# Chunked delta rule: squares moved to later rounds, one product moved ahead, waits split by producer

**Profile.** How to read it: one execution, slowest core, us unless ns; L and a number is a source line. 1 busy time by engine, 2 the same in 40 slices (tenths; PEclk the granted TensorE clock), 3 DMA queues, 4 the chain that set the end, 5 groups by cost and what they waited for, 6 DMA issues and landing times.

```text
span 1949.0 us, 36399 instructions
## 1 busy us (share of the span) xinstructions
PE 1857.4 (95%) x14074; PEld 1708.9 (88%) x14074; DVE 986.2 (51%) x1653; ACT 634.8 (33%) x1102; POOL 825.6 (42%) x708
## 2 busy tenths in 40 slices
PE   7999999999989999999999998888989999999997
PEld 6999998899979999999997886555559999999997
DVE  4888645656455523533565344555552552452452
ACT  4432333444324322222232222434342431221222
POOL 4456534323556545654580000000027654553556
PEclk9999999999989999999999999999999999999999
DMA  5222310000573222222222323886753322222221
GB/s 143 55 75 66 85 41 23 1 1 4 149 204 98 81 87 86 78 84 87 66 75 100 125 72 128 294 313 241 293 164 98 109 86 75 88 86 76 87 65 53
DMA packets 244826, 201.75 MB, mean 104 GB/s; under 512 B 7573, under 2 KB 217751, under 8 KB 244481
## 3 DMA queue, kind: packets, MB, share of 16 engines
q1 hardware_dynamic: 235556, 170.48, 29.1%
q10 hardware_dynamic: 9164, 29.80, 4.2%
HBM read 187.72 MB, written 12.53 MB: 103 GB/s over the span
## 4 chain that ended last, share of the span: by engine, by line
PE 79%; DVE 7%; ACT 4%; issue 3%; ACTq 1%; POOL 1%; DMA 1%; SPq 0%; DVEq 0%; POOLq 0%
PE PS L687 76%; PE PS L690 3%; ACT f L1974 2%; DVE f L1381 2%; DVE f L1451 2%; ACT f L1977 1%; ACTq L2340 1%; DMA f<-in_cache_k 1%; DVE f L1378 1%; ACTq L2338 1%; DVE r L1711 0%; DVE f L1594 0%; POOL r L2441 0%; DVE f L1853 0%; DVE r L1397 0%
## 5 line engine op out<-in xcount | busy, mean ns | idle before, releaser
L687 PE MATMUL PS<-r,r 128*128 128x288 f32 (+2 forms) x9168 | 1312.7, 305 | 6.1 <-DVE r L1397 2.8
L687 PEld LDWEIGHTS PS<-r,r 128*128 128x128 f32 x9168 | 1262.4, 188 | 39.7 <-DVE r L1397 3.5
L1381 DVE TENSOR_TENSOR f<-PS,f 128x512 f32<-128x512 f32 (+10 forms) x439 | 210.3, 507 | 478.3 <-PE PS L687 470.0
L2576 POOL TENSOR_TENSOR r<-f,r 128x1024 fp32r<-128x1024 f32 x128 | 312.2, 2442 | 299.0 <-ACT r L1977 298.5
L1977 ACT ACTIVATE r<-f 128x1024 fp32r<-128x1024 f32 (+3 forms) x251 | 236.3, 953 | 445.2 <-PE PS L687 352.7
L687 PE MATMUL PS<-f,f 128*32 128x256 f32 (+13 forms) x2204 | 238.8, 370 | 19.6 <-ACT f L1977 10.0
L687 PEld LDWEIGHTS PS<-f,f 128*32 128x32 f32 (+5 forms) x2204 | 154.2, 147 | 76.7 <-issue 39.7
L2431 POOL TENSOR_TENSOR f<-f 128x1 f32<-128x1 f32 (+4 forms) x133 | 100.5, 756 | 267.4 <-PE PS L687 195.9
L1977 ACT ACTIVATE f<-PS 128x512 f32<-128x512 f32 (+6 forms) x221 | 118.5, 560 | 279.9 <-PE PS L690 155.3
L690 PE MATMUL PS<-f,f 128*128 128x128 f32 (+7 forms) x1190 | 165.3, 281 | 45.4 <-ACT f L1977 18.2
L1974 ACT ACTIVATE f<-f 128x64 f32 (+7 forms) x212 | 99.7, 489 | 322.2 <-DVE f L1758 179.6
(11 more groups left out here) (76 smaller groups left out, 742.2 us busy)
## 6 DMA issues: line engine op xcount, KB each, us to landing
f<-in_f_w_up SPq DMA_DIRECT2D x88, 512.0 KB, 3.9
f<-in_cache_k SPq DMA_DIRECT2D x64, 512.0 KB, 5.1
f<-in_cache_v ACTq DMA_DIRECT2D x56, 512.0 KB, 6.4
f<-in_a_w_in SPq DMA_DIRECT2D x32, 512.0 KB, 4.1
f<-in_f_w_down SPq DMA_DIRECT2D x32, 512.0 KB, 4.2
f<-in_a_w_out SPq DMA_DIRECT2D x16, 512.0 KB, 5.1
f<-in_w_kv SPq DMA_DIRECT2D x8, 1024.0 KB, 5.2
out<-f SPq DMA_DIRECT2D x13, 512.0 KB, 4.1
```

Of the source, the lines that this page charges most:

```text
L687: return nc.tensor.matmul(out, lhsT, rhs, start=start, stop=stop)
L1381: return V.tensor_tensor(out, a, b, op)
L2576: G_.tensor_tensor(upW.lo2[n], upW.raw2[n], upW.hi_f[n], ALU.subtract).then_inc(w_lo, 1)
```

**Timings so far.**

| | before |
|---|---|
| median of three runs | 1953.35 us |
| profiled execution, its own time | 1951.06 us |
| its span | 1949.0 us |
| TensorE busy in the span | 1857.4 us (95%) |
| VectorE busy | 986.2 us (51%) |
| ScalarE busy | 634.8 us (33%) |
| GpSimd busy | 825.6 us (42%) |
| share of the chain that ended last: TensorE | 79% |
| TensorE busy from 375 to 400 us | 21.61 us |
| TensorE busy from 400 to 425 us | 23.87 us |

**Computes.**

```python
def step(S, inp):                     # one chunk, for every head
    qi, ki, vi, gi, bi = inp
    decay = jnp.exp(jnp.where(tril, gi[..., :, None] - gi[..., None, :], -jnp.inf))
    kb = ki * bi[..., None]
    lmat = jnp.where(strict, jnp.einsum('bhid,bhjd->bhij', kb, ki) * decay, 0.0)
    rhs = jnp.concatenate([vi * bi[..., None], kb * jnp.exp(gi)[..., None]], axis=-1)
    sol = lax.linalg.triangular_solve(lmat + eye, rhs, left_side=True, lower=True, unit_diagonal=True)
    u, w = sol[..., :DV], sol[..., DV:]
    v_new = u - jnp.einsum('bhck,bhkv->bhcv', w, S)
    attn = jnp.einsum('bhid,bhjd->bhij', qi, ki) * decay
    o = (jnp.einsum('bhck,bhkv->bhcv', qi * jnp.exp(gi)[..., None], S)
         + jnp.einsum('bhij,bhjv->bhiv', attn, v_new))
    g_last = gi[..., -1]
    S = (S * jnp.exp(g_last)[..., None, None]
         + jnp.einsum('bhck,bhcv->bhkv', ki * jnp.exp(g_last[..., None] - gi)[..., None], v_new))
    return S, o
...
o = rmsnorm(o, o_gain) * jax.nn.silu(z)
y = o.reshape(B, L, A_VD) @ w_out
```

**Change tried.** ScalarE takes the former chunk's sums of squares, until now all eight behind round 2, as four behind round 5 and four behind round 6; the logarithm moves from behind round 4 to round 6, the exponential from 6 to 7. On VectorE `far(0)`, the masked product of group zero, moves ahead of group one's round 4. TensorE's waits at rounds 2, 7 and 11 are split: it starts when the operands of the first products are there and waits for the others' later; two copies count steps of their own for that (rounds 5.8 and 9.5). In chunk 0 the first two turns after round 1 of group zero swap places.

```diff
--- before.py
+++ after.py
@@ -422,8 +422,8 @@
 
 
         R_PE = [0.5, 1, 2, 2.5, 3, 4, 5, 5.5, 6, 7, 8, 8.5, 9, 10, 11, 12, 13]
-        R_DVE = [1, 3, 4, 4.5, 5, 5.5, 6, 7, 8, 9, 10, 11, 12, 13]
-        R_ACT = [1, 2, 4, 5, 5.5, 6, 7, 9, 10, 11]
+        R_DVE = [1, 3, 4, 4.5, 5, 5.5, 6, 7, 8, 9, 9.5, 10, 11, 12, 13]
+        R_ACT = [1, 2, 4, 5, 5.5, 5.8, 6, 7, 9, 10, 11]
         R_POOL = [1, 1.5, 2, 7]
         ROUNDS = 13
 
@@ -444,6 +444,8 @@
                     order.append((r - 1, 1, it))
                 if r == 1 and it:
                     order.append((ROUNDS, 1, it - 1))
+            if it == 0:
+                order[1:3] = order[2:0:-1]
             return order
 
 
@@ -937,7 +939,15 @@
                         for u in range(4):
                             last = tr(bk(1, u), sl(AM_, u))
                         last.then_inc(gpe[g], 1)
-                    if r > 1:
+                    if r == 2:
+                        pe.wait_ge(gdv[g], len(R_DVE) * c + upto(R_DVE, 1))
+                    elif r == 7:
+                        pe.wait_ge(gdv[g], len(R_DVE) * c + upto(R_DVE, 6))
+                        pe.wait_ge(gac[g], len(R_ACT) * c + upto(R_ACT, 5.8))
+                    elif r == 11:
+                        pe.wait_ge(gdv[g], len(R_DVE) * c + upto(R_DVE, 9.5))
+                        pe.wait_ge(gac[g], len(R_ACT) * c + upto(R_ACT, 10))
+                    elif r > 1:
                         before(g, r - 1, c)
                     if r == 2 and c == 0 and g == 0:
                         pe.wait_ge(tr_evac, 1)
@@ -994,7 +1004,7 @@
                     elif r == 7:
                         for u in range(4):
                             mm(bk(0, u), sl(E4, u), sl(PT, u))
-                        pe.wait_ge(gac[g], len(R_ACT) * c + upto(R_ACT, 5.5))
+                        pe.wait_ge(gac[g], len(R_ACT) * c + upto(R_ACT, 6))
                         for u in range(4):
                             last = mm(bk(1, u), sl(E4T, u), sl(E4, u))
                         if sample:
@@ -1036,6 +1046,7 @@
                     elif r == 11:
                         for u in range(4):
                             mm(bk(0, u), sl(N2, u), sl(N2T, u))
+                        pe.wait_ge(gdv[g], len(R_DVE) * c + upto(R_DVE, 10))
                         for u in range(4):
                             last = mm(bk(2, u), sl(N2T, u), sl(Z2, u))
                     elif r == 12:
@@ -1621,7 +1632,7 @@
                         dve.wait_ge(gdv[g], len(R_DVE) * c + upto(R_DVE, 4 if r == 6 else r - 1))
                         ins = tt(G[:, PT, :], b[0], G[:, PT, :], ALU.add)
                     elif r == 10:
-                        link(copy(G[:, N2T, :], b[1]))
+                        copy(G[:, N2T, :], b[1]).then_inc(gdv[g], 1)
                         act(9)
                         ins = tt(G[:, Z2, :], G[:, Z1, :], b[3], ALU.subtract)
                     elif r == 11:
@@ -1662,6 +1673,8 @@
                     tt(G[:, RR, :], PS[:, 4 * g + 2, :], G[:, DR, :], ALU.mult).then_inc(gdv[g], 1)
 
                 for r, g, c in turns(it):
+                    if r == 4 and g == 1:
+                        far(0)
                     turn(r, g, c)
                     if r == 4 and g == 0 and sample:
                         attention(0)
@@ -1670,7 +1683,6 @@
                     if r == 3 and g == 1:
                         attention(0)
                     if r == 4 and g == 1:
-                        far(0)
                         attention(1)
                     if r == 5 and g == 1:
                         far(1)
@@ -2136,10 +2148,10 @@
                 def behind(r):
 
                     if it:
-                        if r == 2:
-                            out_sums(done, [(gg, raw_out(done, gg)) for gg in range(2)])
-                        if r in (4, 6):
-                            out_factors(r // 2 - 2)
+                        if r in (5, 6):
+                            out_sums(done, [(r - 5, raw_out(done, r - 5))])
+                        if r in (6, 7):
+                            out_factors(r - 6)
                         if r in (8, 10):
                             gg = r // 2 - 4
                             if sample:
@@ -2177,7 +2189,7 @@
                     elif r == 5:
                         ins = copy(G[:, E2T, :], b[3])
                     elif r == 6:
-                        link(copy(G[:, E4, :], b[3]))
+                        copy(G[:, E4, :], b[3]).then_inc(gac[g], 1)
                         ins = copy(G[:, E4T, :], b[2])
                     elif r == 7:
                         ins = copy(G[:, E8, :], b[1])
```

**Estimate beforehand.** The prediction took TensorE, working through the delta rule's rounds in fixed order, as the bound; closing gaps of 3 x 4.3 = 12.8 us, with four fifths (10 us) kept, gave 1943.3 us, range 1936 to 1951.

**After the run.** Faster: a run takes 0.77% less time than it did.

| | before | after |
|---|---|---|
| median of 11 runs each | 1952.06 us | 1936.24 us |
| ratio, 95% interval | | 0.9923, 0.991 to 0.9937 |
| profiled execution, its own time | 1951.06 us | 1935.8 us |
| its span | 1949.0 us | 1933.7 us |
| TensorE busy | 1857.4 us (95%) | 1854.8 us (96%) |

The kernel is 15.8 us faster by the medians. TensorE makes the same 14074 products and transposes as before; its busy time fell by 2.6 us, the span by 15.3 us. What went are gaps.

The account below looks back on a forecast made before the run.

Parts of the forecast that it names:

- five gaps: TensorE's waits in the third prompt chunk, 1.80, 0.79, 0.56, 0.52 and 0.61 us, together 4.28 us, all to close.
- The mis-sized term: Gaps of about 4.3 us in each of three chunks, a bound of 12.8 us, of which 10 us was kept.
- four fifths: Share of the 12.8 us bound kept as gain, 10 us, since engines released early uncover other waits.
- the sample chunk: The chunk expected to have other products that fill its gaps, so not counted in the gain.
- a true dependency: A 0.25 us gap in the third prompt chunk, expected to stay and not counted in the 4.28 us.
- next to nothing: What the first chunk's changed order was expected to add to the gain.
- the place feared as tight: On ScalarE, the logarithm's table load behind the second portion of squares, each portion about 1.3 us.
- The strongest way to a slower kernel: Sample chunk and states end on unmoved loads and updates; table load delays round 7's copy over a microsecond per chunk; 1955 us.

**Why the gain came, and was larger than predicted.**

**The forecast and the result.** The prediction said that TensorE stops at five gaps, 4.28 us together, in each of three chunks, that the change closes them, and that 10 us of the 12.8 us stay as a gain: from 1953.35 us, the median of three runs, to 1943.3 us, range 1936 to 1951. Measured, the median fell by 15.8 us, from 1952.06 to 1936.24 us. The mechanism was right, gaps of TensorE that a change of order closes; the size was short, 10 us where 15.8 came. That 1936.24 lies inside the range, by 0.24 us, is in part luck: the eleven runs of the kernel after go from 1930.38 to 1944.13 us.

**The main cause.** TensorE works through the rounds in order and was held up once per chunk by a chain that ran through ScalarE: copy of round 2, eight squares of the former chunk's output, copy of round 4, VectorE's addition, round 5. The squares, which no round of this chunk needs, held ScalarE for 2.44 us in this chain (380.25 to 382.69 us in the trace before). With them and the logarithm and exponential that follow them moved to later rounds, and nothing else changed, the period of a chunk (from one chunk's round 2 to the next one's) fell from 54.78 to 52.45 us and the kernel's time to 1944.55 us. With these alone put back into the changed kernel, the period rose from 50.45 to 54.15 us and the time from 1936.24 to 1947.72 us. Of the 14.8 us that the chunks together became shorter, the move is worth 7.0 us by itself and 11.6 us with the rest in place. What the squares' move gives without the logarithm's and the exponential's was not tried; at round 5 only the squares stand in the chain.

**Why the parts don't add.** The prediction priced every gap by itself. With only TensorE's waits at rounds 2, 7 and 11 split, about 2 us of gaps a chunk could close, and the period fell by 0.1 to 0.6 us. The split at round 2 did let ScalarE's copy of round 4 come earlier, by 0.4 us (its end 7.5 us behind the start of round 1's transposes of group one, 7.9 us before). But VectorE's addition behind it took 1.45 us, where it had taken 0.69, and the gap at round 5 grew by the difference, from 1.80 to 2.55 us. The addition had begun near the end of one of GpSimd's products; now it began near the start of one. In the kernel before, from the timelines of VectorE and GpSimd:

```profile
383.42 0.69 DVE L1381 TENSOR_TENSOR f<-f,f 128x512 f32<-128x512 f32 x1 [4.66 <-ACT f L1977]
382.52 1.04 POOL L2431 TENSOR_TENSOR f<-f,f 128x512 f32<-128x512 f32 x1
```

The product in the kernel with only the waits split, whose addition begins at 379.61 us and takes 1.45 us:

```profile
379.47 1.04 POOL L2440 TENSOR_TENSOR f<-f,f 128x512 f32<-128x512 f32 x1
```

And in the kernel after:

```profile
373.19 1.67 DVE L1392 TENSOR_TENSOR f<-f,f 128x512 f32<-128x512 f32 x1 [1.45 <-ACT f L1989]
373.05 1.27 POOL L2443 TENSOR_TENSOR f<-f,f 128x512 f32<-128x512 f32 x1
```

In all three the addition ends 0.55 us behind the end of the product that was running when it began (384.11 and 383.56, 381.06 and 380.51, 374.87 and 374.32 us). So it does in 69 of the 70 VectorE instructions of this form that begin during a GpSimd instruction in the chunks of the eight kernels; the 70th began 0.05 us before that end and took 0.69 us, as did the two that met no GpSimd instruction.

Behind the gap of 2.55 us the granted clock read 0.50, the level of 1.2 GHz, for about 3 us, and the products lost another 1.58 us. With the waits split at rounds 7 and 11 only, and round 2 waiting as before, the gap was 1.79 us, the clock 1.00 and the period 53.44 us. With the squares out of the way the same three splits gave 1.48 us. In the two kernels that had gaps of 2.55 us, the one with only the waits split and the one with the squares put back, 0.50 followed each of the six; 1.00 followed every gap of 1.80 us. The Trainium skill, page "TensorE: Matmul & The Clock Gate", Part 1, has the clock halved when the engine has been idle and released by activity. The trace agrees in kind, with these six stretches at 0.50.

**The mis-sized term.** The prediction took three chunks at 4.28 us, a bound of 12.8 us, and kept four fifths, 10 us, because a waiting engine that is let go uncovers other waits. Measured, the second to fourth chunk gave 4.33 + 4.29 + 3.51 = 12.13 us, 95% of the bound. The last of the three takes in the sample chunk, which gave nothing, as forecast: from the last round of the fourth chunk to the first product of the sample states it is 64.31 us before and 64.33 after. Waits did remain, 0.35 us ahead of round 2 and 0.32 us ahead of round 5 in each period. But two things not counted made up for them: a gap of 0.17 us ahead of round 2 of group zero also closed, and a gap costs more than its length. The run of products with the 0.56 us gap inside took 394.18 - 387.00 = 7.18 us before and 384.11 - 377.76 = 6.35 us after, 0.83 us less. Where the 4.33 us between round 2 of the second and of the third chunk came from, measured from the start of the work ahead of each gap to the start of work behind it:

| gap ahead of | listed before | listed after | saved |
|---|---|---|---|
| round 5, group zero | 1.80 us | 0.32 us | 1.48 us |
| far part, group zero | 0.56 | none | 0.82 |
| round 11, group one | 0.61 | none | 0.67 |
| round 7, group one | 0.51 | none | 0.60 |
| round 2, group one | 0.79 | 0.35 | 0.44 |
| round 2, group zero | 0.17 | none | 0.35 |
| round 3, group one | 0.25 | none | -0.02 |

The five gaps that the prediction priced gave 4.01 us and the one of 0.17 us, which it left out, 0.35. The 0.25 us that it called a true dependency are no longer listed, but the dependency stayed, as it said: from round 2's transposes to round 3's products it is 380.32 - 379.00 = 1.32 us before and 372.55 - 371.20 = 1.35 us after. TensorE's timeline before, the two gaps that the prediction did not count as a gain:

```profile
374.03 0.63 PE L690 MATMUL PS<-f,f 128*128 128x128 f32 x4 [0.17 <-ACT f L1977]
...
380.32 1.16 PE L687 MATMUL PS<-f 128*128 128x128 f32 x8 [0.25 <-ACT f L1977]
```

**The first chunk.** The prediction gave it next to nothing, thinking of its changed order alone. It saved 2.65 us, the larger part of what the forecast lacked beside the 2.1 us above. Its gaps at rounds 6, 7 and 11 (0.23, 0.52 and 0.61 us in the trace before) and those of round 2 of the second chunk (0.17 and 0.79 us) are of the same kind as the later chunks', and the splits and the far part act there too; it only has no squares. Its changed order gained nothing: from the last turn of the projections to round 3 of group one took 9.71 us with the splits in the old order and 10.57 us with the splits in the new one, 10.62 us before.

**What held.** The squares' new place costs nothing: ScalarE still waited 0.73 us for TensorE behind the table load, the place feared as tight. The strongest way to a slower kernel, that the sample chunk and the states would end on loads or updates that don't move up, did not come about: the first product of the sample states moved from 545.97 to 530.37 us, and from there to the end it is 1403.0 us before and 1403.3 us after.

**What stays open.** After the change VectorE's addition, 1.67 us long, is what is left of the gap at round 5: it begins 0.14 us behind the start of a GpSimd product of 1.27 us. No run moved GpSimd's products, so that they hold the addition up is read from the times in the traces, and what another order of them would give was not tried. The Trainium skill, page "GPSIMD Engine Reference", section 8, says that GpSimd shares its SBUF interfaces with VectorE and contends with instructions of two SBUF inputs. The trace agrees, with the 69 of 70 cases above. Open too is why a gap of some 2.3 us was followed by the lower clock in one execution and not in others.

**To carry to other kernels.**

Put work that nobody waits for soon where its engine has slack, and not between two links of the chain that feeds the busiest engine; here 2.44 us of ScalarE cost TensorE up to 3.7 us a chunk. Gaps along one chain are not separate prices: letting a chain start 0.4 us earlier here brought an addition to the start of another engine's instruction, and the 0.75 us lost there and the lower clock behind the longer gap ate up what three closed gaps gave. So look at what runs beside each link at its new time, and price the small gaps with the long wait taken out: without the squares the same splits gave 1.48 us a chunk. And read a gap's cost from the start of the work before it to the start of the work behind it, with the granted clock there, not from its length alone.

**What the runs showed of the hardware that was not expected.**

- A gap of TensorE of 2.55 us left the granted clock at 0.50 for about 3 us behind it in all six cases, a gap of 1.80 us in none of the nine cases of the three kernels that have it. Between them it differs: at the start of the first chunk a gap of 2.31 us was followed by 1.00 in the trace before and by 0.50 in that of the kernel with only rounds 7 and 11 split, and a gap of 2.37 us in the kernel after by 1.00. The length of one gap does not decide alone: with the split waits taken out of the kernel after, gaps of 0.54 and 1.66 us with 0.6 us of work between them were followed by 0.50.
- A VectorE instruction of 128x512 fp32 with both operands in SBUF took 0.69 us where no GpSimd instruction ran; where it began during one, it ended 0.54 to 0.56 us behind that one's end in 69 of 70 cases, and so took up to 1.8 us.
- A short gap of TensorE costs a little more than its length: 0.83 us for one shown as 0.56 us. Products of 128x128 follow each other every 0.11 us (144 in 16.58 us) but are listed as 0.28 us long, and a gap is counted from the end of the last one only.
